# A hybrid diffusion block: repeated groups leave the filter spectra and the forward transform, ScalarE writes the copies

## The edit

The filter spectra have three groups of matmuls per order in place of five, and ScalarE writes the other two from the same banks; the row of the first bin is zeroed with a scale taken from a column in the table. The convolution's forward transform has three groups in place of four, and ScalarE writes the fourth, with its halves swapped, from PSUM to `swapped`. The tables in `dft_forward` and `dft_filter` shrink to match. The order of the work around the spectra changes on ScalarE and on TensorE, and waits are moved.

```diff
                 return sb(here, name, shape, dt)
 
         spec = place("filter_spectra", 0, [BINS, 2, 5, HY_W])
-        dftf = place("dft_forward", 20, [P, 2, 4 * BINS])
+        dftf = place("dft_forward", 20, [P, 2, 3 * BINS])
         dfti = place("dft_inverse", 24, [BINS, 3, L])
         UV = place("hyena_v", 27, [P, 4, TOK])
         UX = [place("hyena_x1", 35, [P, 4, TOK]), place("hyena_x2", 43, [P, 4, TOK])]
...
         def mod_rows(l, i):
             return mrow if l or 2 <= i < LATE_TRIP else mrow0[:]
         decays = [place("decay0", 59, [P, 2, 2, HY_W]), place("decay1", 88, [P, 2, 2, HY_W])]
-        dftks = [place("dft_filter0", 79, [P, 2, 9 * HALF]), place("dft_filter1", 96, [P, 2, 9 * HALF])]
+        dftks = [place("dft_filter0", 79, [P, 2, 7 * HALF]), place("dft_filter1", 96, [P, 2, 7 * HALF])]
         taps = place("filter_taps", 67, [P, 2, 2, HY_W])
         tapss = [taps[:], decays[1][:].rearrange("p c o w -> p o c w")]
         fw3 = place("filter_w3", 75, [P, 2, HY_W])
...
         mslot1, mslot2 = place("mod0_units_d", 27, [P, 2048]), place("mod0_units_e", 59, [P, 2048])
         mslots_late = [place(f"mod0_units_late{n}", kb, [P, 2048]) for n, kb in enumerate((0, 8, 16, 28))]
         VT = place("tokens_major", 51, [P, 2, HY_W])
+        swapped = place("upper_bins_swapped", 55, [BINS, HY_W])
         Y = place("product_spectrum", 59, [BINS, 3, HY_W])
         pt = place("product_terms", 75, [BINS, 2, HY_W])
         zt = place("conv_sum", 79, [P, 4, L])
...
         c_ac = sem("c_ac")
         y_t, y_vt, y_d, y_y, y_i, y_z = (sem("y_" + s) for s in ("t", "vt", "d", "y", "i", "z"))
         y_hi, y_lo = sem("y_hi"), sem("y_lo")
+        y_sw = sem("y_swapped")
         a_s, a_sc, a_ex, a_t, a_pt, a_o = (sem("a_" + s) for s in ("s", "sc", "ex", "t", "pt", "o"))
         a_on, a_ot, a_hi, a_lo = (sem("a_" + s) for s in ("on", "ot", "hi", "lo"))
         a_bias = sem("a_bias")
...
 
         def spectrum_bank(l, q):
 
-            return (q + 2) % 8 if l else (0, 1, 2, 3, 6, 7)[q % 6]
+            return q + 2 if l else (0, 1, 2, 3, 6, 7)[q]
 
         norm_c0 = [0, 0, 0, L, L, L]
         pooled = [0, 6, 6, 6, 0, 0]
...
                       bias=mod[:, mb + k, s:s + 1]).then_inc(n_hi, 1)
 
             def spectrum_out(l, q):
-                act.wait_ge(f_pe, 11 * l + 4 + q)
-                A(spec[:, q // 5, q % 5, :], PS[:, spectrum_bank(l, q), :], ACT.Copy).then_inc(f_ac, 1)
+                act.wait_ge(f_pe, 7 * l + 4 + q)
+                o, g = q // 3, q % 3
+                bins = PS[:, spectrum_bank(l, q), :]
+                if g == 0:
+                    A(spec[:, o, 0, :], bins, ACT.Copy)
+                    A(spec[:, o, 2, :], bins, ACT.Copy).then_inc(f_ac, 1)
+                elif g == 1:
+                    A(spec[:, o, 1, :], bins, ACT.Identity, scale=dftks[l][:, 0, 6 * HALF:6 * HALF + 1])
+                    act.wait_ge(f_ac, 6 * l + 4 + q)
+                    A(spec[0:1, o, 2, :], bins[0:1, :], ACT.Copy).then_inc(f_ac, 1)
+                else:
+                    A(spec[0:HALF, o, 3, :], bins[0:HALF, :], ACT.Copy)
+                    A(spec[HALF:BINS, o, 3, :], bins[0:HALF, :], ACT.Copy)
+                    A(spec[0:HALF, o, 4, :], bins[HALF:BINS, :], ACT.Copy, scale=-1.0)
+                    A(spec[HALF:BINS, o, 4, :], bins[HALF:BINS, :], ACT.Copy).then_inc(f_ac, 1)
 
             def filter_arg(j):
                 act.wait_ge(f_pe, j + 1)
...
                     for k in range(6, DK):
                         norm_square(0, k)
                     norm_root(0)
-                    for q in range(5):
+                    for q in range(4):
                         spectrum_out(0, q)
                     hi(0, 0, 0)
-                    for q in range(5, 7):
-                        spectrum_out(0, q)
+                    early = 4
+                else:
+                    spectrum_out(l, 0)
+                    norm_root(2)
+                    for q in range(1, 3):
+                        spectrum_out(l, q)
+                    early = 3
+                for q in range(early, 6):
+                    norm_hi(2 * l, SHIFT1, HH, 2 * (q - early), 2)
+                    spectrum_out(l, q)
+                norm_hi(2 * l, SHIFT1, HH, 2 * (6 - early), 6)
+                if l == 0:
                     hi(1, 1, 0)
-                    early = 7
-                else:
-                    for q in range(2):
-                        spectrum_out(l, q)
-                    norm_root(2)
-                    for q in range(2, 5):
-                        spectrum_out(l, q)
-                    early = 5
-                for q in range(early, 10):
-                    spectrum_out(l, q)
-                    norm_hi(2 * l, SHIFT1, HH, 2 * (q - early), 2)
-                norm_hi(2 * l, SHIFT1, HH, 2 * (10 - early))
+                norm_hi(2 * l, SHIFT1, HH, 2 * (9 - early))
 
                 for n in range(U_U):
                     u = b["u"] + n + 2
...
                         for c in range(2):
                             last = A(VT[:, c, :], PS[:, 4 + c, :], ACT.Copy)
                         last.then_inc(y_vt, 1)
+                        act.wait_ge(y_d, 2 * n + 2)
+                        A(swapped[0:HALF, :], PS[HALF:BINS, 4, :], ACT.Copy)
+                        A(swapped[HALF:BINS, :], PS[0:HALF, 4, :], ACT.Copy).then_inc(y_sw, 1)
                         units = QK_AT[l][n - 4 * l]
                         qkv_hi(units[0])
                         if o == 1:
...
                 ns = 2 - l
                 def decayed(l):
 
-                    dve.wait_ge(f_pe, 11 * l + 3)
+                    dve.wait_ge(f_pe, 7 * l + 3)
                     dve.wait_ge(tap_in[l], 16 * 3)
                     for o in range(2):
                         for pc in range(2):
...
                         link(TT(pt[:, 1, :], aim, F[:, 2], ALU.mult))
                         TT(Y[:, 0, :], Y[:, 0, :], pt[:, 0, :], ALU.subtract)
                         link(TT(Y[:, 1, :], Y[:, 1, :], pt[:, 1, :], ALU.add))
-                        dve.wait_ge(y_d, 2 * n + 2)
+                        dve.wait_ge(y_sw, n + 1)
                         TT(Y[:, 2, :], PS[:, 4, :], F[:, 3], ALU.mult)
-                        link(TT(pt[:, 0, :], PS[:, 5, :], F[:, 4], ALU.mult))
+                        link(TT(pt[:, 0, :], swapped[:], F[:, 4], ALU.mult))
                         TT(Y[:, 2, :], Y[:, 2, :], pt[:, 0, :], ALU.add).then_inc(y_y, 1)
                         if l:
                             lo(b["qkv"] + units[0] + 2, units[0] % 2)
...
                         mod_turn(0, 1 + n)
                     if l == 0 and n < LATE_TRIP - 2:
                         mod_units(0, 2 + n)
+                    if n == 0:
+                        pe.wait_ge(f_ac, 4 + 6 * l + 4 - 2 * l)
 
             def filter_taps(l):
                 pe.wait_ge(tap_in[l], 16 * 3)
...
                                   start=True, stop=True)
                 last.then_inc(f_pe, 1)
 
-            def filter_spectra(l, first=0, end=10):
+            def filter_spectra(l, first=0, end=6):
                 for q in range(first, end):
                     bank = spectrum_bank(l, q)
                     if q == 0:
...
                         norm_sums(2, [DK - 1])
                     if bank == 7:
                         pe.wait_ge(n_rt, 2 * l + 1)
-                    if l and q == 6:
-                        pe.wait_ge(evac, evb[0]["down"] + DK)
-                    reuse = 8 if l else 6
-                    if q >= reuse:
-                        pe.wait_ge(f_ac, 10 * l + 5 + q - reuse)
-                    o, g = q // 5, q % 5
+                    o, g = q // 3, q % 3
                     for c in range(2):
-                        if g == 3:
-                            for h in range(2):
-                                last = MM(PS[h * HALF:(h + 1) * HALF, bank, :], dftks[l][:, c, 6 * HALF:7 * HALF], tapss[l][:, o, c, :],
-                                          start=c == 0, stop=c == 1)
-                        else:
-                            f = 7 * HALF if g == 4 else g * BINS
-                            last = MM(PS[:, bank, :], dftks[l][:, c, f:f + BINS], tapss[l][:, o, c, :],
-                                      start=c == 0, stop=c == 1)
+                        last = MM(PS[:, bank, :], dftks[l][:, c, g * BINS:(g + 1) * BINS], tapss[l][:, o, c, :],
+                                  start=c == 0, stop=c == 1)
                     last.then_inc(f_pe, 1)
 
             pe.wait_ge(mlp_in, 16)
...
             mod_units(0, 0)
             filter_spectra(0, 2, 3)
             mod_turn(0, 0)
-            filter_spectra(0, 3, 6)
             mod_units(0, 1)
-            filter_spectra(0, 6, 7)
+            filter_spectra(0, 3, 4)
             mod_turn(0, 1)
-            filter_spectra(0, 7)
+            filter_spectra(0, 4)
             conv_items = 0
             att_n = att_q = 0
```

(13 more changed lines are left out.)

## What the kernel has to compute

```python
def fft_long_conv(u, h, bias):
    L = u.shape[1]
    uf = u.astype(jnp.float32)
    spec = jnp.fft.rfft(uf, n=2 * L, axis=1) * jnp.fft.rfft(h, n=2 * L, axis=0)[None]
    y = jnp.fft.irfft(spec, n=2 * L, axis=1)[:, L // 2:L // 2 + L]
    return (y + uf * bias.astype(jnp.float32)).astype(u.dtype)

def hyena(u, conv_w, conv_b, w1, b1, w2, b2, w3, freq, bias):
    L = u.shape[1]
    u = short_conv(u, conv_w, conv_b)
    v, x1, x2 = jnp.split(u, 3, axis=-1)
    h = implicit_filters(L, w1, b1, w2, b2, w3, freq)
    z = x1 * fft_long_conv(v, h[0], bias[0])
    return x2 * fft_long_conv(z, h[1], bias[1])

# layer l: the branch beside attention, before the channel mixer
hl = modulate(rmsnorm(xl, norm1_g[l]), mod_l[0], mod_l[1])
q_l, k_l, v_l, u_l, ga_l, gb_l = split_proj(hl @ w_in[l])
o_att = neighbourhood_attention(heads(q_l), heads(k_l), heads(v_l), heads(k_c), heads(v_c), rpb[l])
o_hy = hyena(u_l, *hy_l)
```

## Baseline

| | before |
|---|---|
| time, median of 3 runs | 1948.33 us (1947.94 to 1949.6) |
| the profiled execution's own time | 1946.0 us |
| its span in the profile | 1944.1 us |
| granted TensorE clock, mean | 0.994 |
| TensorE matmul busy | 1884.3 us (97%) |
| VectorE busy | 626.0 us (32%) |
| ScalarE busy | 460.1 us (24%) |
| chain that ended last, by engine | PE 87%, DVE 6%, DMA 3%, ACT 2%, issue 2% |

### Profiler output for the unedited kernel

How to read it: one execution, slowest core, us unless ns; L and a number is a source line. 1 busy time by engine, 2 the same in 40 slices (tenths; PEclk the granted TensorE clock), 3 DMA queues, 4 the chain that set the end, 5 groups by cost and what they waited for, 6 DMA issues and landing times.

```text
span 1944.1 us, 43452 instructions
## 1 busy us (share of the span) xinstructions
PE 1884.3 (97%) x20106; PEld 1373.3 (71%) x20106; DVE 626.0 (32%) x892; ACT 460.1 (24%) x626; POOL 43.4 (2%) x53
## 2 busy tenths in 40 slices
PE   8999999999899999999998899999999999999997
PEld 3677776787688887776877886656666666666765
DVE  3545456444423332226645651001010111101012
ACT  4221144332433342114314441000000000000001
POOL 0000000002000001100000010000000000000000
PEclk9999999999999999999999998999999999999999
DMA  9721111126122326732332388999999999999991
GB/s 367 295 103 43 69 66 65 55 90 247 45 107 86 108 73 269 315 112 94 123 110 76 119 322 350 365 397 354 365 371 381 389 369 376 343 401 361 409 349 45
DMA packets 65489, 436.73 MB, mean 225 GB/s; under 512 B 7264, under 2 KB 8416, under 8 KB 21792
## 3 DMA queue, kind: packets, MB, share of 16 engines
q1 hardware_dynamic: 60992, 405.07, 54.6%
q0 software_dynamic: 4320, 28.96, 3.8%
HBM read 432.95 MB, written 1.05 MB: 223 GB/s over the span
## 4 chain that ended last, share of the span: by engine, by line
PE 87%; DVE 6%; DMA 3%; ACT 2%; issue 2%; SPq 0%; POOL 0%; DVEq 0%; ACTq 0%
PE psum L1878 24%; PE psum L1400 12%; PE psum L1923 11%; PE psum L1402 11%; PE psum L1401 11%; PE psum L1594 2%; PE psum L1447 2%; PE psum L1600 2%; DMA mod_units_e<-in_w_mod 1%; DVE squares L977 1%; PE psum L1518 1%; DVE h_lo L970 1%; PE psum L1635 1%; PE psum L1657 1%; PE psum L1853 1%
## 5 line engine op out<-in xcount | busy, mean ns | idle before, releaser
L1878 PE MATMUL psum<-expert_units,gathered 128*32 128x256 f32 (+1 forms) x9216 | 469.5, 363 | 1.1 <-issue 1.0
L1878 PEld LDWEIGHTS psum<-expert_units,gathered 128*32 128x32 f32 x9216 | 303.1, 110 | 154.9 <-issue 7.2
L1400 PE MATMUL psum<-h_hi,units_hi 128*128 128x512 f32 (+1 forms) x928 | 346.2, 373 | 13.0 <-DVE h_lo L970 5.9
L1402 PE MATMUL psum<-h_hi,units_lo 128*128 128x512 f32 (+1 forms) x928 | 334.9, 361 | 0.0
L1401 PE MATMUL psum<-h_lo,units_hi 128*128 128x512 f32 (+1 forms) x928 | 334.8, 361 | 0.0
L924 DVE TENSOR_TENSOR units_lo<-raw_units,units_hi 128x2048 fp32r<-128x2048 f32 (+2 forms) x88 | 175.1, 1991 | 322.4 <-ACT units_hi L564 322.3
L564 ACT ACTIVATE units_hi<-raw_units 128x2048 fp32r<-128x2048 f32 (+2 forms) x88 | 147.2, 1673 | 483.5 <-PE psum L1402 421.9
L1923 PE MATMUL psum<-expert_units,expert_midT 128*32 128x256 f32 x4080 | 225.3, 379 | 0.0
L1400 PEld LDWEIGHTS psum<-h_hi,units_hi 128*128 128x128 f32 x928 | 175.3, 189 | 53.2 <-issue 19.6
L1402 PEld LDWEIGHTS psum<-h_hi,units_lo 128*128 128x128 f32 x928 | 175.5, 189 | 27.2
L1923 PEld LDWEIGHTS psum<-expert_units,expert_midT 128*32 128x32 f32 x4080 | 135.8, 110 | 83.0 <-issue 1.0
(11 more groups left out here) (268 smaller groups left out, 2008.4 us busy)
## 6 DMA issues: line engine op xcount, KB each, us to landing
expert_units<-in_moe_up SPq DMA_DIRECT2D x128, 1024.0 KB, 8.1
expert_units<-in_moe_w SPq DMA_DIRECT2D x88, 1024.0 KB, 6.8
expert_units<-in_moe_up_rest SPq DMA_DIRECT2D x64, 768.0 KB, 5.1
raw_units<-in_w_in SPq DMA_DIRECT2D x40, 1024.0 KB, 4.9
raw_units<-in_ffn_w SPq DMA_DIRECT2D x22, 1024.0 KB, 4.9
mod_units<-in_w_mod POOLq DMA_DIRECT2D x20, 1024.0 KB, 10.4
raw_units<-in_ffn_w SPq DMA_DIRECT2D x16, 704.0 KB, 4.8
raw_units<-in_w_pab SPq DMA_DIRECT2D x16, 512.0 KB, 3.5
```

Source lines behind the costliest of these rows:

```text
L1400: MM(o, wh, xh, start=first, stop=False)
L1402: return MM(o, wl, xh, start=False, stop=last)
L1878: ins = MM(o[GRP * q:GRP * (q + 1), :], G[:, k, at, GRP * s:GRP * (s + 1)], W[:, kk, c, :], start=k == 0 and rr % 2 == 0, stop=k == DK - 1 ...
```

## Timing with the edit

About level: a run takes 0.23% less time than it did.

| | before | after |
|---|---|---|
| time, median of 20 runs each | 1948.95 us | 1944.35 us (1940.84 to 1949.53) |
| ratio of the two | | 0.9977, 95% interval 0.997 to 0.9984 |
| the profiled execution's own time | 1946.0 us | 1945.84 us |
| its span in the profile | 1944.1 us | 1944.0 us |
| granted TensorE clock, mean | 0.994 | 0.987 |

The kernel is 4.6 us faster, a little less than half of what was forecast. The two profiled spans are equal by chance: the execution profiled of before lies 3 us under the median of its kernel, the one of after 1.5 us over. They are therefore read stage by stage, not by their ends. One execution among the experiments, of the kernel with both orders put back, took 6675.7 us where the others of that kernel took 1937.8 to 1943.7; it is left out of the times, and as it was the profiled one, that kernel has no trace to read.

The account below looks back on a forecast made before the run. TensorE, busy for 97% of the span, was taken as the bound except where VectorE or ScalarE sets the pace. Savings of 8.8 + 1.2 - 0.5 = 9.5 us gave 1939 us, range 1934 to 1944.

Parts of the forecast that it names:

- The convolutions: Six convolutions, both layers: each loses 1.76 us of TensorE, but layer 1's first gains nothing; 8.8 us saved.
- The spectra of layer 1: Layer 1's spectra: first norm items go 2.7 us sooner, longer ScalarE copies take about 1.5 back; 1.2 us saved.
- The opening of layer 0: Layer 0's spectra stretch: modulation at most 2 us earlier, four-piece copy and moved weight copy cost 2.5; 0.5 us lost.

Follow-up runs that it names:

- both orders put back: Changed kernel, layer 0: TensorE's spectra 3 to 5 before the second modulation group, ScalarE's weight copies before spectrum 3 and norm items; 1940.2 us, ratio 0.9957.

## Looking back

### Why the prediction was right in its direction and wrong in its size

The forecast was 1939 us, 9.5 us less than before, in a range of 1934 to 1944; the kernel took 1944.35, 4.6 us less. The sum had three terms: what the convolutions save, what the spectra of layer 1 save, and what the spectra's new order costs in the opening of layer 0. That TensorE's queue gets shorter where it sets the pace was right, the first two terms were right, and the third was wrong.

- **The convolutions, 8.8 us forecast.** Right. Each loses one of four transform groups, and TensorE has no slack in them. With this part of the change alone the kernel took 1939.9 us against 1948.7. In the traces layer 0's four convolutions gave 6.7 us (112.0 to 105.3), against 7.0 from the sum. In layer 1 one of the two gave nothing, as forecast: VectorE's products set the start of its inverse transform, and TensorE now waits 1.6 us there.
- **The spectra of layer 1, 1.2 us forecast.** Right. Sixteen norm items pass through VectorE and ScalarE there; the forecast was that they start earlier and lose part of it to ScalarE's longer copies. From the weight part on VectorE ahead of the items to the one behind them it was 27.60 us before and 26.32 after. The items began earlier, and ScalarE's four copies in one piece, for the upper bins, stalled them by 1.36 us. Of the 7.7 us of matmuls removed there, TensorE could use this much; the rest became waiting for norm items (5.4 us of waits in this stretch, against 2.2 before) and matmuls at a lower clock (0.66 in 900 to 910 us, against 1.00).
- **The opening of layer 0, 0.5 us of loss forecast.** This is the step that failed. The opening lost 6.7 us in the profiled execution. The prediction said that the modulation, which VectorE needs before the norm items, comes at most 2 us earlier, and that copies of ScalarE placed between the items cost 2.5. These interruptions were right (1.56 us from the four copies in one piece, 0.95 from a weight copy). The start was wrong: the items began 3.35 us later (49.06 against 45.71), not 2 us sooner. It was priced by when the data arrive (the first weight unit at about 38 us), and not by what stands ahead in each engine's queue. The change moved the fourth of the six spectra (spectrum 3) on TensorE behind the second modulation group, whose last weights land at 35.3 us, while ScalarE kept its copy of that spectrum ahead of the first weight copy. So that weight copy, which began at 37.8 to 38.3 us, with the landing of its data, in the traces where nothing stood ahead of it, began at 44.8. And TensorE, with three spectra taken from in front of the group, stood still for 3.4 us; its clock then fell to half, and the group took 6.57 us in place of 3.66. Where the clock fell later, in the trace of the spectra's part alone, the modulation was indeed ready 1.7 us sooner than before, and the items still began 0.5 us late, because VectorE waited 2.19 us for that weight copy.

The main cause of the measured outcome: the convolutions gave their 8.8 us, and the spectra's part took half of it back, for the most part by the order it sets in the opening of layer 0. Alone it made the kernel slower, 1953.9 us against 1948.7, although it takes 15 us of matmuls off TensorE: the opening lost 3.8 us in the trace of that kernel and 6.7 in that of the whole change (the half clock fell on the modulation group only in the second), and layer 1 gave 0.6 us back in the first and 1.3 in the second.

That the order makes most of the loss is shown by putting it back. With TensorE's spectra ahead of the modulation group again, and no copy touched, the transposes that follow the opening began 4.6 us sooner than in the changed kernel; with both weight copies of ScalarE moved ahead instead, 4.4 us sooner; with both orders mended and the last two spectra's copies behind the norm items, 7.5 us sooner. The kernels took 1941.8, 1943.1 and 1939.0 us against 1944.35. The marks are of one execution each, and only the last of these times is clear of the noise. The copies as such had a smaller share: the four in one piece stalled the items of layer 0 by 1.55 to 1.56 us wherever they stood among them.

What stays open, first: about 2 of the 5.2 us by which the spectra's part alone was slower (3 of the 6.4 that the ratio gives) lie outside these two stretches. In its trace 1.5 us are lost between 376 and 386 us, where a spell of half clock falls into the engine's work (0.57 in 382 to 386 us), and TensorE waits 1.3 us for modulation weights between 800 and 866 us; that wait was 0.2 us in the trace of before and 2.5 us in that with TensorE's order put back. Of the 6.7 us in the opening, 0.7 come behind the norm items; 0.3 of this kind is in the trace of the convolutions' part alone too.

Second, the clock: the mean granted clock was 0.987 in the kernel after and 0.986 to 0.988 in the variants with the spectra's part, and 0.992 in the kernel before and with the convolutions' part alone. By (1 - 0.987) x 1944 x 2 that is an estimated 50 us at half clock against 31. Some of these spells follow TensorE's waits for norm items (0.72 in 50 to 56 us and 0.66 in 900 to 910 us in the kernel after), where they are for the most part hidden under the items. Others come far from the change: in the kernel after the mean clock in 380 to 400 us was 0.93, against 1.00 before, and the stage there came 1.6 us later, though TensorE had the same wait of 2.24 us just ahead in both traces. Whether the change brings those about was not tried; they may be why the medians moved by 2 to 3 us less than the marks when an order was put back.

### What to carry to other kernels

When matmuls leave a stretch that waits for data, ask what they were filling: here 5.5 us of work stood in front of a group whose data came late, 3.4 us of it cost nothing, and taking it away brought 3.4 us of waits and, behind them, a lower clock. When groups are reordered on one engine, follow the in-order queue of each engine that consumes them: a copy that needs a late group holds up everything behind it, however early that is ready. Price such a stage by the last entry in the queue ahead, and then by the data; and time the two halves of a change apart, since here one half gave 8.8 us and the other took 5.2.

### What the runs showed of the hardware

A ScalarE copy of 512 columns from PSUM cost nearly the same whatever its partitions: 0.60 us for 128 x 512, 0.59 for 64 x 512 and 0.57 for 1 x 512, so the split into halves doubled the price here and the single row cost as much as a tile. The copy of 128 x 512 that takes its scale from a column of the table was longer, 0.68 us. ScalarE in layer 1 of the kernel after:

```profile
889.57 0.68 ACT L625 ACTIVATE filter_spectra<-psum,dft_filter 128x512 f32<-128x512 f32 x1
890.14 0.57 ACT L627 ACTIVATE filter_spectra<-psum 1x512 f32<-1x512 f32 x1
890.70 0.59 ACT L629 ACTIVATE filter_spectra<-psum 64x512 f32<-64x512 f32 x1
...
894.62 0.60 ACT L622 ACTIVATE filter_spectra<-psum 128x512 f32<-128x512 f32 x1
```

TensorE's granted clock fell where the engine had waited 3.4 us for the modulation weights (0.72 between 30 and 40 us), and was 1.00 there before the change and with TensorE's order put back. Where such a spell begins was not the same in each execution: behind 3.4 us of waits it struck the modulation group in one trace (6.57 us), and behind 2.65 us of waiting at the same place in another the group ran at full clock and the spell came later, for 3 us of difference. And one wait of 2.24 us, from 376 us on, had a spell of half clock behind it in the kernel after and none in the kernel before.
